# Hybrid mixers: seven of eight z and q tiles in three passes of hi and lo parts, with the mask and pick table loaded later

**Profile.** The page is one execution under the profiler, slowest core; times in us unless marked ns, Lnnn a source line. Parts: engine busy times, 40 slices in busy tenths (PEclk is TensorE's granted clock), DMA queues, the critical chain, the costliest instruction groups (busy, mean ns, idle before and its releaser), DMA issues.

```text
span 2470.5 us, 30661 instructions
## 1 busy us (share of the span) xinstructions
PE 2347.5 (95%) x12338; PEld 1914.4 (77%) x12338; DVE 1392.0 (56%) x2101; ACT 1165.6 (47%) x1928; POOL 33.7 (1%) x50
## 2 busy tenths in 40 slices
PE   7999999999999999999999899989899999989998
PEld 6888576888878885767788788876688788757886
DVE  5653874465665638744665656444565565535665
ACT  5543544454555525444554545324555455445553
POOL 0001000000000010000000000000000000000000
PEclk9999999999999999999999999999999999999999
DMA  7662432366656624232666466332466566404663
GB/s 221 190 212 100 157 103 103 119 180 191 192 155 198 202 102 168 98 110 103 188 188 200 141 193 191 120 120 87 118 201 199 155 188 195 166 34 128 197 187 111
DMA packets 446117, 383.59 MB, mean 155 GB/s; under 512 B 12557, under 2 KB 376090, under 8 KB 445850
## 3 DMA queue, kind: packets, MB, share of 16 engines
q1 hardware_dynamic: 445706, 380.58, 49.5%
q10 hardware_dynamic: 272, 1.05, 0.1%
HBM read 380.54 MB, written 1.05 MB: 154 GB/s over the span
## 4 chain that ended last, share of the span: by engine, by line
PE 89%; DVE 6%; ACT 3%; issue 1%; DMA 1%; POOL 1%; SPq 0%; ACTq 0%
PE psum L445 26%; PE psum L468 18%; PE psum L450 14%; PE psum L709 8%; PE psum L717 7%; PE psum L571 3%; PE psum L1288 2%; PE psum L678 1%; PE psum L631 1%; DVE arena_r L407 1%; PE psum L700 1%; DVE hat L282 1%; PE psum L891 1%; PE psum L298 1%; DVE ring_r L556 1%
## 5 line engine op out<-in xcount | busy, mean ns | idle before, releaser
L445 PE MATMUL psum<-arena_r 128*128 128x512 f32 x2816 | 710.9, 395 | 4.5 <-ACT arena_r L402 4.5
L445 PEld LDWEIGHTS psum<-arena_r 128*128 128x128 f32 x2816 | 522.9, 191 | 107.5 <-DVE arena_r L313 6.2
L468 PE MATMUL psum<-arena_r 128*128 128x512 f32 x2112 | 513.0, 392 | 6.5 <-DVE arena_r L517 6.5
L468 PEld LDWEIGHTS psum<-arena_r 128*128 128x128 f32 x2112 | 385.2, 188 | 82.4 <-issue 9.7
L407 DVE TENSOR_TENSOR arena_r<-gu_w,arena_r 128x1024 fp32r<-128x1024 f32 x352 | 429.3, 1222 | 7.6 <-ACT arena_r L402 7.6
L450 PEld LDWEIGHTS psum<-arena_r 128*128 128x128 f32 x2816 | 385.0, 191 | 27.6
L485 ACT ACTIVATE arena<-psum 128x512 f32<-128x512 f32 x176 | 105.1, 597 | 626.8 <-PE psum L450 626.8
L510 DVE TENSOR_TENSOR arena<-psum,arena 128x512 f32<-128x512 f32 x176 | 121.7, 691 | 493.9 <-ACT arena L485 493.5
L450 PE MATMUL psum<-arena_r 128*128 128x256 f32 x2816 | 393.4, 283 | 0.0
L402 ACT ACTIVATE arena_r<-gu_w 128x1024 fp32r<-128x1024 f32 x352 | 368.9, 1051 | 0.0
L418 DVE TENSOR_TENSOR arena_r<-dn_w,arena_r 128x1024 fp32r<-128x1024 f32 x176 | 214.5, 1219 | 3.5 <-ACT arena_r L413 3.5
(11 more groups left out here) (280 smaller groups left out, 2068.5 us busy)
## 6 DMA issues: line engine op xcount, KB each, us to landing
gu_w<-in_ffn_w_gate SPq DMA_DIRECT2D x176, 512.0 KB, 3.9
gu_w<-in_ffn_w_up SPq DMA_DIRECT2D x176, 512.0 KB, 5.3
dn_w<-in_ffn_w_down SPq DMA_DIRECT2D x176, 512.0 KB, 5.8
ring<-in_w_in SPq DMA_DIRECT2D x14, 2048.0 KB, 8.5
ring<-in_ev_w_in SPq DMA_DIRECT2D x5, 2048.0 KB, 8.5
ring<-in_cross_wk SPq DMA_DIRECT2D x4, 2048.0 KB, 8.9
ring<-in_cross_wv SPq DMA_DIRECT2D x4, 2048.0 KB, 7.8
ring<-in_w_out SPq DMA_DIRECT2D x4, 2048.0 KB, 8.8
```

Of the source, the lines that this page charges most:

```text
L445: PE.matmul(psum[:, g, :], gu_hi_t[:, s, j, k * P:(k + 1) * P], flat(hT_parts[:, k, :, :]), start=(k == 0), stop=False, skip_group_check=True)
L468: t = PE.matmul(psum[:, ACC[2 * i + half], :], l[:, s, i * P:(i + 1) * P], r[:, s, half * 512:(half + 1) * 512], start=(b == 0 and p == 0) ...
```

**Starting point.**

| what | value |
|---|---|
| median of three runs | 2475.24 us |
| profiled execution, its time | 2471.78 us |
| profiled execution, its span | 2470.5 us |
| mean granted TensorE clock | 0.985 |
| TensorE, VectorE, ScalarE busy | 95%, 56%, 47% of the span |
| chain that ended last: TensorE, VectorE, ScalarE | 89%, 6%, 3% |
| ScalarE copy of 128x1024 f32 to fp32r (L402), mean | 1.05 us |
| granted clock, 229 to 434 us | 1.00 |
| granted clock, 437.5 to 444 us (cross attention begins) | 0.75 |
| granted clock, 444 to 450 us | 0.99 |

**Computes.**

```python
def hybrid_mixer(h, w_in, lb, out_norm_w, fox_bf, w_out):
    z = h @ w_in                                  # (256, 1024) @ (1024, 3592)
    hq, hf, hi, hg, fq, fk, fv, ff = jnp.split(z, offsets, axis=-1)
    logf_h = jnp.logaddexp(jnp.log(lb32), jnp.log1p(-lb32) + jax.nn.log_sigmoid(hf))
    k_h = (1.0 - lb32) * jax.nn.sigmoid(-hf)
    q_h = jax.nn.silu(hq)
    o_h = hgrn2_chunk_scan(heads(q_h), heads(k_h), heads(hi), heads(logf_h))
    o_h = rms_norm(o_h, out_norm_w) * jax.nn.silu(hg)
    o_f = forgetting_attention(heads(fq), heads(fk), heads(fv), log_sigmoid(ff + fox_bf))
    return jnp.concatenate([o_h, o_f], axis=-1) @ w_out
```

**Change tried.** The first tile of z stays as it was. The tokens are split once into hi and lo parts (`hy_parts`, over the room of qf, kf, vf, pick and mask), the other three tiles of z and the four of q are split piece by piece, and each is multiplied in three passes of single-pass products. The last two pieces of q are split between the steps of the gate chain. Since `hy_parts` lies where pick and the mask land, their loads move behind that of vh, which waits for the last tile of q.

```diff
+    hy_parts = arena_r[:, take.at[0]:take.at[0] + 2 * KT * S].rearrange("p (c k n) -> p c k n", c=2, k=KT)
     qf, kf = take(HEADS_F // 2, S), take(HEADS_F // 2, S)
...
         SP.wait_ge(*dn_done[f, FB - 1, 1])
-        SP.dma_start(pick, c["pick"]).then_inc(*mix_in.tick((l, "pick")))
-        SP.dma_start(hy_mask, c["causal"]).then_inc(*mix_in.tick((l, "mask")))
         sp_load(SP, (l, "q"), part("q"), product[l, "mk", 3])
         sp_load(SP, (l, "hg"), part("hg"), product[l, "z", 3])
         sp_load(SP, (l, "vh"), part("vh"), product[l, "q", 3])
+        SP.dma_start(pick, c["pick"]).then_inc(*mix_in.tick((l, "pick")))
+        SP.dma_start(hy_mask, c["causal"]).then_inc(*mix_in.tick((l, "mask")))
...
+    HY_SPLIT = [("z", j) for j in range(1, 4)] + [("q", j) for j in range(4)]
...
+    def act_hy_tokens(ACT, l):
+        for k in range(KT):
+            ACT.wait_ge(*plain_done(MIX_NORM(l), k))
+        ACT.activation(hy_parts[:, 0, :, :], hT[:, :, :], ACTF.Copy).then_inc(*hy_hi.tick((l, "tokens")))
+
+    def dve_hy_tokens(DVE, l):
+        DVE.wait_ge(*hy_hi[l, "tokens"])
+        DVE.tensor_tensor(hy_parts[:, 1, :, :], hT[:, :, :], hy_parts[:, 0, :, :].bitcast(F32),
+                          ALU.subtract).then_inc(*hy_lo.tick((l, "tokens")))
+
+    def act_hy_piece(ACT, l, p):
+        ACT.wait_ge(*loaded((l, HY_SPLIT[p][0])))
+        if p >= 3:
+            ACT.wait_ge(*product[(l,) + HY_SPLIT[p - 3]])
+        else:
+            ACT.wait_ge(*turned[MIX_NORM(l), KT - 1])
+        ACT.activation(piece_hi(p), hy_weight(l, p, ring), ACTF.Copy).then_inc(*hy_hi.tick((l, p)))
+
+    def dve_hy_piece(DVE, l, p):
+        DVE.wait_ge(*hy_hi[l, p])
+        DVE.tensor_tensor(hy_weight(l, p, ring_r), hy_weight(l, p, ring), piece_hi(p).bitcast(F32),
+                          ALU.subtract).then_inc(*hy_lo.tick((l, p)))
+
+    def pe_hy_split(PE, l, p):
+        key = (l,) + HY_SPLIT[p]
+        if p == 0:
+            PE.wait_ge(*hy_lo[l, "tokens"])
+        PE.wait_ge(*hy_lo[l, p])
+        b = product_at[key] = bank(PE, product_out[key])
+        for ps, (w, half) in enumerate(((piece_hi(p), 0), (piece_hi(p), 1), (hy_weight(l, p, ring_r), 0))):
+            for k in range(KT):
+                t = PE.matmul(psum[:, b, 0:S], w[:, k, :], hy_parts[:, half, k, :], start=(ps == 0 and k == 0), stop=(ps == 2 and k == KT - 1))
+        t.then_inc(*product.tick(key))
+
     def pe_hybrid(PE, l):
...
-        for part, count in (("z", 4), ("q", 4), ("hg", 2), ("vh", 2)):
-            for j in range(count):
+        pe_job(PE, l, "z", 0)
+        for p in range(len(HY_SPLIT)):
+            pe_hy_split(PE, l, p)
+        for part in ("hg", "vh"):
+            for j in range(2):
                 pe_job(PE, l, part, j)
...
         act_plain(ACT, n)
-        for j in range(4):
+        act_hy_tokens(ACT, l)
+        act_hy_piece(ACT, l, 0)
+        act_hy_piece(ACT, l, 1)
+        act_job(ACT, l, "z", 0)
+        act_hy_piece(ACT, l, 2)
+        for j in range(1, 3):
             act_job(ACT, l, "z", j)
+            act_hy_piece(ACT, l, 2 + j)
+        act_job(ACT, l, "z", 3)
...
         ACT.activation(flat(hy_u), flat(hy_u), ACTF.Exp, scale=-1.0).then_inc(*gates_act.tick((l, "exp")))
+        for p in (5, 6):
+            act_hy_piece(ACT, l, p)
...
         DVE.tensor_scalar(flat(hy_d), flat(hy_u), 1.0, None, ALU.add).then_inc(*gates_dve.tick((l, "d")))
+        for p in (5, 6):
+            dve_hy_piece(DVE, l, p)
...
         dve_plain(DVE, n)
+        dve_hy_tokens(DVE, l)
+        for p in range(5):
+            dve_hy_piece(DVE, l, p)
         dve_gates(DVE, l)
```

More of the change, by code:

```diff
@@ L230, in program @@
     cq_hi, cq_lo = signal("cq_hi"), signal("cq_lo")
+    hy_hi, hy_lo = signal("hy_hi"), signal("hy_lo")
     rot_raw, rot_swapped, rot_part, rot_done = (signal(n) for n in ("rot_raw", "rot_swapped", "rot_part", "rot_done"))
@@ L839, in pe_job, with hy_weight @@
             pe_project_T(PE, (l, part, j), weights((l, part), KT, 512), j * P, P, hT, emptied, n)
+    HY_SPLIT = [("z", j) for j in range(1, 4)] + [("q", j) for j in range(4)]
+    def hy_weight(l, p, of):
+        part, j = HY_SPLIT[p]
+        return weights((l, part), KT, 512, of)[:, :, j * P:(j + 1) * P]
+    def act_hy_tokens(ACT, l):
[27 more added lines that the diff above has]
+        t.then_inc(*product.tick(key))
     def pe_hybrid(PE, l):
```

**After the run.** Run time went up by 0.58%.

After the change the median of seven runs is 2493.47 us (2483.19 to 2495.72). Against the kernel before, timed beside it, the ratio is 1.0058, 95% interval [1.0037, 1.0078]: slower by 0.58%, 14.4 us of 2475.24. The two medians lie further apart, 18.2 us, but the seven runs spread over 12.5 us, so the text goes by the ratio and its interval. The profiled execution took 2489.4 us, its span 2488.0, its mean granted clock 0.979 (before: 0.985).

A forecast was written before the change was run, and what follows sets the result against it. TensorE was taken as the limit, VectorE's gate chain close behind: 4.1 us late against 1.3 us of slack, about +3 us a layer, +6 in two, with TensorE's saving mostly eaten by stalls; forecast 2482 us, range 2473 to 2490.

The forecast's parts named there:

- three passes save TensorE time but not the kernel: Seven z and q tiles: 2.88 us each instead of 3.47, 4.1 us a layer saved, mostly eaten by waits ahead of hg.
- VectorE's gate chain has only about 1.3 us of slack: VectorE's multiply ends at 296.83 us, TensorE reaches the first diagonal sums at 298.1: 1.3 us of slack.
- splitting the last two q pieces inside the gate chain makes TensorE wait at the first diagonal sums: Two 1.22 us subtractions, a wait for ScalarE and z 1.3 us later: chain 4.1 us late, TensorE waits about 3.
- the first three-pass tile waits 3.0 us for the token split: Second z tile, held by token split and its weights' subtraction, starts at about 235.6 us against 232.6: 3.0 us stall.
- this costs 3 us a layer, 6 in all: Hybrid stages: later steps follow TensorE rigidly, nothing is regained, so +3 us a layer, +6 in two.
- moving mask and pick costs nothing: Their later loads in the hybrid stages cost nothing, as they are needed only after 298 us.
- the clock stays: The forecast of +6 us contained no loss from TensorE's clock; a clock drop was only the strongest other way.
- strongest other way: The stall drops TensorE's clock; all three z tiles at the slow rate add 6.7 us a layer, 2494 us; no own chance.
- The case held likeliest, within 0.5%: Whole kernel's time within 0.5% of the kernel before: chance 0.82, against 0.02 faster and 0.16 slower.

**Why the prediction was half right.**

The main cause of the measured slowdown is TensorE's granted clock, 8 to 11 of the 14.4 us, and not the work or the waits in the hybrid stages. Over 17 runs of the changed kernel the span averages 2489.6 us, and span times (1 - granted clock), the low-clock part, is 54.3 us, against about 43 in the kernel before. The rest grew by 3.3 us. The largest single piece sits in the even mixer, the third of the four, which the change does not touch: with nothing but six matmuls put into a 2.4 us wait of TensorE there, the changed kernel fell from 1.0058 to 1.0031 times the kernel before, about 7 us, and its low-clock part to 45.5 us, while the same six matmuls did nothing for the kernel before (1.0002).

- **That three passes save TensorE time but not the kernel: right.** A tile of z or q takes 2.85 us instead of 3.47. With all of z in f32 and q in three passes, hg began 1.94 us earlier, and TensorE then waited 2.94 us for VectorE at the first diagonal sums.
- **That VectorE's gate chain has only about 1.3 us of slack: right.** The trace before has 1.21 us between the end of VectorE's last multiply and TensorE's first diagonal sums. With two q tiles alone in three passes, and nothing in the chain's way, the first sums came 1.30 and 1.21 us earlier, and 0.27 us of slack was left.
- **That splitting the last two q pieces inside the gate chain makes TensorE wait at the first diagonal sums: right.** The forecast was 3 us; the wait measured 2.7. With those two tiles in f32 it was gone, and the first sums came 1.55 us late instead of 3.86.
- **That the first three-pass tile waits 3.0 us for the token split: right**, 2.83 us.
- **That this costs 3 us a layer, 6 in all: about right.** With matmuls put into both new waits of a layer (ahead of the first three-pass tile and of the first diagonal sums), so that the clock held there, the first sums came 2.3 us late in either layer, 4.6 in all. After the change they came 3.5 to 3.9 us late; 1.2 to 1.6 of that goes with the low clock behind the first stall. With the even mixer's wait filled as well, the low-clock part was 43.4 us, as before the change, and the ratio 1.0025, about 6 us; part of that was a wait of 2.3 us for a weight load in the second layer that the changed kernel had at 1.0 us, so the near agreement is in part chance.
- **That moving mask and pick costs nothing: right as far as it was seen.** With two q tiles alone in three passes, and the same later loads, TensorE had no wait left at the first sums. The moved loads were not tested by themselves.
- **That the clock stays: wrong, and this is the step that failed.** The sum had no term for it; the low clock was only its strongest other way, and that one priced the z tiles alone (three slow tiles, 6.7 us a layer). Measured, one tile a layer was slow (4.45 and 4.24 us instead of 2.85), and the greater part came 600 us and more later, in the even mixer, 7.0 and 12.5 us longer in two traces. So 2482 us (the sum itself gives 2475.2 + 6 = 2481.2) was too low by 7.6 against 2475.24 x 1.0058 = 2489.6. That this lies inside the range (2473 to 2490), by 0.4 us, is luck, since nothing in the sum was set aside for the low clock; the plain median of 2493.5 lies outside. The case held likeliest, within 0.5%, was missed by 0.08%.

The Trainium skill, on the page TensorE: Matmul & The Clock Gate, Part 1, says that the number of matmuls that run slow differs between runs of one kernel. The traces agree: the same changed kernel had an even mixer of 195.2 and of 200.7 us.

What stays open: why the same wait in the even mixer keeps 2.4 GHz in the kernel before and loses it in the changed one. It is not the length of the wait (2.44 us before, 2.40 and 2.61 after). A shift seems enough: 10.8 us of busy work added to the kernel before cost 20 us by the ratio, 6.4 of it low clock, and two q tiles alone, which shortened the way to the first sums, still raised the low-clock part from 43.3 to 51.1 us. Nor is that wait the only place: in five traces, one of them of the kernel before with the wait filled, the clock fell some 10 us ahead of it, where TensorE had no wait. Where in time the wait falls is argued from this and was not set by itself.

**What to carry to other kernels.**

Before a faster product on a busy engine is counted, follow what its output feeds: here a side chain on VectorE had 1.2 to 1.3 us of slack, so any saving of TensorE ahead of that meeting point beyond it was waited away, and the two subtractions of 1.2 us put into the chain were paid nearly in full (2.3 us). Look also at stages far behind the change, at waits of TensorE that cost nothing now and at rows of narrow matmuls: with everything shifted by a few microseconds the clock fell at either here, and a section of short matmuls behind such a wait then stayed slow for 14 and 27 us. Split a run's span by its granted clock before giving a difference of half a per cent to the code that was edited.

**What the runs showed of the hardware that was not expected.**

- The clock can fall without a wait. In the even mixer, a row of f32 matmuls of 128 columns ends some 10 us ahead of the wait for the weight load. In the kernel before with nothing but 10.8 us of work added, TensorE counted as busy throughout from 1605 to 1635 us, and the granted clock fell to 0.5 at 1628 us, towards the end of that row, for 6.8 us (columns: us, busy us of TensorE, its weight loads, VectorE, ScalarE and GpSimd; granted clock; DMA share; GB/s):

```profile
1621.75 8.03 PE L717 MATMUL psum<-ring,heads_hi 128*128 128x128 f32 x64
1629.60 6.25 PE L709 MATMUL psum<-heads_hi,ring 128*128 128x256 f32 x16
```

```profile
1605.00:1620.00 15.00, 15.00 (x86) 13.39 (x85) 4.20 (x14) 1.71 (x5) 0.00 (x0) 1.00 0.06 14
1620.00:1628.00 8.00, 8.00 (x66) 7.77 (x65) 2.00 (x6) 2.41 (x5) 0.00 (x0) 1.00 0.63 239
1628.00:1635.00 7.00, 7.00 (x22) 5.96 (x22) 0.92 (x3) 0.19 (x1) 0.00 (x0) 0.52 0.53 142
```

  The tile behind the row took 6.25 us instead of 3.70. The clock fell at the same row with two q tiles alone in three passes, with the last two q tiles in f32, with all of z in f32, and in the kernel before with six matmuls in the wait; in the trace of the kernel before it stayed at 1.00 there.
- A low stretch can last although TensorE is busy. In the even mixer, over 1640 to 1660 us of the second trace of the changed kernel, TensorE counted as busy all the time, with 256-column f32 matmuls and 30-column ones in turn, at a granted clock of 0.50. Once up, the same code ran at 1.00.
- Waits of equal length do not always cost the same. An idle of 3.25 us ahead of the memory keys left the clock at 1.00 in the first layer of the kernel before, and the same 3.25 us in its second layer ended at 1.2 GHz, which lasted 3.4 us; the 2.83 us ahead of the first three-pass tile dropped it in both traces of the changed kernel and in both layers. Six matmuls in that gap kept it up.
- A load on the path varies. TensorE waits in each hybrid stage for 2 MB of the memory keys' weights; its landing took 7.6 us in the trace before, and 9.0 to 9.3 us in both layers of the kernel with the added work and of that with two q tiles alone in three passes, where the wait was 2.2 to 2.6 us instead of 0.8. The kernel with the added work moves no load, so it does not take the later mask and pick; the cause stays open. In the second layer with the last two q tiles in f32 the landing took 10.1 us and the wait 3.4. There the clock fell within the wait and stayed low for 6.8 us, and that hybrid stage was 7.0 us longer than before. What TensorE waited for in that stretch (releaser, us in total, times, longest; "issue" because the profile shows no releaser):

```profile
PE psum L710 <- issue: 3.4, 1, 3.4
```
